# An encoder trunk on eight cores: attention with 64-row score matmuls and tiles of 128 keys by 512 queries

### What is the reference?

```python
q = q.reshape(B, S, 4, 2, 64)   # 4 heads, 2 maps each, 64 wide
k = k.reshape(B, S, 4, 2, 64)
v = v.reshape(B, S, 4, 128)
mask = key_chunk[None, :] <= q_chunk[:, None]      # chunks of 64 positions
s = einsum('bhmqd,bhmkd->bhmqk', qb, k) * 64 ** -0.5
p = softmax(where(mask, s, -inf))
a = p[:, :, 0] - lam * p[:, :, 1]                  # differential attention
o = einsum('bhqk,bhkd->bhqd', a, v)
o = rms_norm(o, subln_g) * (1.0 - lam_init)
y_a = o * silu(g_a)                                # then w_branch, merge, w_out
```

### What was edited?

Scores become tiles of 128 keys by 512 queries, 40 a head, each map in a bank of its own (banks 0 and 1, or 2 and 3), by two matmuls that contract over 64 rows each, the upper and the lower half. Q is kept once. The mask matmul has 64 rows a map instead of one row for both. The exponential takes both banks in one instruction. The outputs of four query tiles and two maps lie in banks 4 to 6, three to a bank. Items run on from head to head, and the units between tiles are spread evenly, still eight matmuls at a time. The root mean square moves from ScalarE to GpSimd (power of -0.5). The transposes of head 3 follow the first pooling unit. Ring loads and the buffers PTB (three of 2 x 512), ONB and RS are laid out anew.

```diff
-ITEMS = [(pos, qb, kt) for pos, qb in enumerate(QORDER) for kt in range(2 * qb + 2)]
+ITEMS = [(h, qb, kt, kt - 4 * qb) for h in range(4) for qb in range(4) for kt in range(4 * qb + 4)]
+NI = len(ITEMS) // 4
+def background(h):
+    te = [("TE", h - 1, 0), ("TE", h - 1, 1)] if h > 0 else []
+    qk = [("QK", h + 1, u) for u in range(8)] if h < 3 else []
+    return qk[:3] + te[:1] + qk[3:5] + te[1:] + qk[5:]
+def background_due(h, i):
+    n = 8 * len(background(h))
+    return min(n, n * (i + 1) // (NI - 3) // 8 * 8)
+def o_place(j, m):
+    a = 2 * j + m
+    return 4 + a // 3, (a % 3) * 130
...
+        def scores(g):
+            h, qb, kt, r = ITEMS[g]
+            c0 = 128 * max(r, 0)
+            b0 = 2 * (g % 2)
...
+            open_bank(("S", l, g), b0 + 1)
+            for m in range(2):
+                rows = slice(64 * m, 64 * m + 64)
+                ins = pe.matmul(out=PS[:, b0 + m, c0:512], lhsT=M.QK[rows, h % 2, 1, kt * 128:(kt + 1) * 128],
+                                rhs=M.QK[rows, h % 2, 0, qb * 512 + c0:(qb + 1) * 512],
+                                start=True, stop=(r < 0), skip_group_check=True)
+            if r >= 0:
+                for m in range(2):
+                    rows = slice(64 * m, 64 * m + 64)
+                    ins = pe.matmul(out=PS[:, b0 + m, c0:c0 + 64], lhsT=M.MA[rows, :], rhs=M.MB[rows, :],
+                                    start=False, stop=True, skip_group_check=True)
+            filled(ins, ("S", l, g))
+        def weighted(g):
+            h, qb, kt, r = ITEMS[g]
+            wait_drained(("S", l, g))
+            for j in range(max(r, 0), 4):
+                for m in range(2):
+                    b, c = o_place(j, m)
+                    first = kt == 0 and c == 0
+                    if first:
+                        open_bank(("O", l, h, qb, b), b)
+                    ins = pe.matmul(out=PS[:, b, c:c + 130], lhsT=M.PTB[:, g % 3, m, j * 128:(j + 1) * 128],
+                                    rhs=M.VA[:, kt, h, 0:130], start=first, stop=(r == j), skip_group_check=True)
+                    if (r, j, m) in ((1, 1, 0), (2, 2, 1), (3, 3, 1)):
+                        filled(ins, ("O", l, h, qb, b))
...
+        scores(0)
+        scores(1)
+        for g in range(4 * NI):
+            h = g // NI
+            if g + 2 < 4 * NI:
+                scores(g + 2)
+            weighted(g)
+            for n in range(background_due(h, g % NI - 1) if g % NI else 0, background_due(h, g % NI)):
+                background_matmul(h, n)
...
+            if ui == 0:
+                for half in range(2):
+                    for u in range(8):
+                        te_matmul(3, half, u)
...
+            drain(act.activation(out=M.PTB[:, g % 3, :, c0:512], in_=PS[:, b - 1:b + 1, c0:512], func=AF.Exp,
+                                 scale=0.125), b)
...
-        dve.memset(M.QK[64:128, :, 0, :], 0.0).then_inc(S.zero, 1)
-        dve.memset(M.QK[0:64, :, 1, :], 0.0).then_inc(S.zero, 1)
...
         def onb(h):
-            dve.wait_ge(S.osq, 4 * l + h + 1)
-            step(dve.reciprocal(out=ST2[:, 32:48], in_=ST2[:, 16:32]))
-            stepped()
+            dve.wait_ge(S.orstd, 4 * l + h + 1)
...
+        def o_out(h, qb, j, free):
...
+            stepped()
+            step(dve.tensor_scalar(out=M.T1[:], in0=PS[:, b1, c1:c1 + 128], scalar1=M.RS[:, 2 * j + 1:2 * j + 2],
+                                   scalar2=ST[:, 8:9], op0=ALU.mult, op1=ALU.mult))
+            stepped()
+            ins = dve.scalar_tensor_tensor(out=M.OUN[:, tt, :], in0=PS[:, b0, c0:c0 + 128], scalar=M.RS[:, 2 * j:2 * j + 1],
+                                           in1=M.T1[:], op0=ALU.mult, op1=ALU.add)
+            if free is None:
+                step(ins)
+                stepped()
+            else:
+                drain(ins, free)
+                wait_drained(("O", l, h, qb, free))
...
+            dve.scalar_tensor_tensor(out=M.JO[:], in0=M.OUN[:, tt, :], scalar=1.0, in1=M.OUN[:, tt, :],
+                                     op0=ALU.mult, op1=ALU.mult, accum_out=ST2[:, tt:tt + 1]).then_inc(S.oss, 1)
...
         for h in range(4):
+            if h > 0:
+                onb(h - 1)
+            for i in range(NI):
+                _, qb, kt, r = ITEMS[h * NI + i]
+                if r == 1:
+                    weights_recip(h, qb, 4, 3)
+                    o_out(h, qb, 0, None)
+                elif r == 2:
+                    weights_recip(h, qb, 5, 3)
+                    o_out(h, qb, 1, 4)
+                    o_out(h, qb, 2, 5)
+                elif r == 3:
+                    weights_recip(h, qb, 6, 2)
+                    o_out(h, qb, 3, 6)
...
+            pool.wait_ge(S.oss, 64 * l + 16 * (h + 1))
+            pool.tensor_scalar(out=M.OR[:, 0, :], in0=M.ST2[:, 0:16], scalar1=1.0 / 128, scalar2=EPS, op0=ALU.mult,
+                               op1=ALU.add).then_inc(S.oms, 1)
+            pool.wait_ge(S.oms, 4 * l + h + 1)
+            pool.tensor_tensor(out=M.OR[:, 1, :], in0=M.OR[:, 0, :], in1=M.NHALF[:], op=ALU.pow).then_inc(S.orstd, 1)
```

More of the change, by code:

```diff
@@ L19 @@
 NPP = 33
-QORDER = (7, 0, 6, 1, 5, 2, 4, 3)
 NP = 16 + 1040
@@ L90, in build @@
     M.rcnt_d = din("rcnt", [128, 4, 16])
-    M.mask_a_d = din("mask_a", [1, 128])
-    M.mask_b_d = din("mask_b", [1, 128])
+    M.mask_a_d = din("mask_a", [128, 128])
+    M.mask_b_d = din("mask_b", [128, 64])
     M.y_d = nc.dram_tensor("y", [T, D], F32, kind="ExternalOutput").ap()
@@ L108, in build @@
     M.JL = sb("JL", [128, 2, 64], F32)
-    M.MA = sb("MA", [1, 128], BF16)
-    M.MB = sb("MB", [1, 128], BF16)
+    M.MA = sb("MA", [128, 128], BF16)
+    M.MB = sb("MB", [128, 64], BF16)
+    M.NHALF = sb("NHALF", [128, 16], F32)
+    M.OR = sb("OR", [128, 2, 16], F32)
     M.PS = nc.alloc_psum_tensor("PS", [128, 8, 512], F32)
@@ L114, in build @@
     with tmp("LAMV", [128, 4, 64], F32) as M.LAMV, tmp("VA", [128, NT, 4, 130], BF16) as M.VA, \
-            tmp("QK", [128, 2, 3, T], BF16) as M.QK:
+            tmp("OUN", [128, NT, 128], F32) as M.OUN, tmp("PTB", [128, 3, 2, 512], BF16) as M.PTB, \
+            tmp("QK", [128, 2, 2, T], BF16) as M.QK:
+        with tmp("RS", [128, 8], F32) as M.RS, tmp("T1", [128, 128], F32) as M.T1, tmp("JO", [128, 128], F32) as M.JO:
+            pass
         with tmp("XS", [128, 2, D], BF16) as M.XS, tmp("JA", [128, D], BF16) as M.JA:
[L117 to L120, removed]
             pass
@@ L124, in build @@
                 tmp("WB", [128, NP], F32) as M.WB, tmp("PL", [128, 2, 1024], BF16) as M.PL, \
-                tmp("T16", [128, 16], F32) as M.T16, tmp("TMPB", [128, 2, 512], BF16) as M.TMPB:
+                tmp("T16", [128, 16], F32) as M.T16, tmp("TMPB", [128, 2, 512], BF16) as M.TMPB, \
+                tmp("ONB", [128, NT, 128], BF16) as M.ONB:
             pass
@@ L148, in build @@
     S.drained = [sem(f"bank_drained{b}") for b in range(8)]
-    S.lam_exp, S.ss, S.sq, S.osq = sem("lam_exp"), sem("x_squares"), sem("x_roots"), sem("o_roots")
+    S.lam_exp, S.ss, S.sq = sem("lam_exp"), sem("x_squares"), sem("x_roots")
     S.ssq, S.vn, S.pss, S.psq = sem("sgu_roots"), sem("sgu_scaled"), sem("out_squares"), sem("out_roots")
@@ L156, in build @@
     S.pssum, S.xd, S.swz = sem("out_sums"), sem("x_upper_done"), sem("sw_masked")
+    S.nhalf, S.oms, S.orstd = sem("minus_half_set"), sem("o_mean_squares"), sem("o_rstd")
     S.yb, S.ycp, S.m0, S.mg, S.xp = sem("yb_done"), sem("yc_gated"), sem("m0_done"), sem("mg_done"), sem("x_lower_done")
@@ L250, in pe_program, with qk_matmul @@
         holder = {}
-        def qk_unit(h, u, b):
+        def qk_matmul(h, u, k, b):
+            if u == 0 and k == 0:
+                holder["W"] = k8(weights(l, f"QK{h}"), 256)
+            key = ("QK", l, h, u)
+            if k == 0:
+                open_bank(key, b)
+            col0, tb = (u // 4) * 128, u % 4
+            ins = pe.matmul(out=PS[:, b, :], lhsT=holder["W"][:, k, col0:col0 + 128],
+                            rhs=HT[:, k, tb * 512:(tb + 1) * 512], start=(k == 0), stop=(k == 7))
+            if k == 7:
+                filled(ins, key)
+            if u == 7 and k == 7:
+                last_use[(l, f"QK{h}")] = key
@@ L253, in qk_unit, with te_matmul @@
+        def te_matmul(h, half, u):
+            key = ("TE", l, h, half)
             if u == 0:
-                holder["W"] = k8(weights(l, f"QK{h}"), 256)
-            proj_fm(holder["W"], (u // 4) * 128, u % 4, ("QK", l, h, u), b)
+                pe.wait_ge(S.onb, 4 * l + h + 1)
+                open_bank(key, 7)
+            ins = pe.transpose(out=PS[:, 7, :].bitcast(BF16)[:, u * 128:(u + 1) * 128], in_=M.ONB[:, half * 8 + u, :],
+                               identity=M.IDENT[:])
             if u == 7:
-                last_use[(l, f"QK{h}")] = ("QK", l, h, 7)
+                filled(ins, key)
@@ new lines, in background_matmul @@
+        def background_matmul(h, n):
+            kind, hh, u = background(h)[n // 8]
```

(125 more changed lines are left out.)

### What does the profiler show before the change?

How to read it: one execution, slowest core, us unless ns; L and a number is a source line. 1 busy time by engine, 2 the same in 40 slices (tenths; PEclk the granted TensorE clock), 3 DMA queues, 4 the chain that set the end, 5 groups by cost and what they waited for, 6 DMA issues and landing times.

```text
span 1689.2 us, 27782 instructions; the slowest of 8 cores (1673.2 to 1689.2 us)
## 1 busy us (share of the span) xinstructions
PE 1483.7 (88%) x8976; PEld 771.3 (46%) x9120; DVE 759.5 (45%) x1490; ACT 755.4 (45%) x1350; POOL 338.8 (20%) x297
## 2 busy tenths in 40 slices
PE   2899899879897999999838998998798979999997
PEld 1345566644443444444324465566343434444443
DVE  4424545466364224422644145554653642253225
ACT  6226676845453223222362366768453522232223
POOL 1000000004033333333300000000140423333343
PEclk9899999989998999999958999999899989999999
DMA  8321220201411544543330201110023123446442
GB/s 242 56 26 14 26 26 2 27 1 15 83 29 29 85 69 67 84 85 59 46 60 15 30 8 27 26 17 11 1 33 64 29 40 74 81 116 122 84 78 101
DMA packets 43354, 88.14 MB, mean 52 GB/s; under 512 B 2256, under 2 KB 33744, under 8 KB 39120
## 3 DMA queue, kind: packets, MB, share of 16 engines
q0 software_dynamic: 36592, 65.57, 25.4%
q1 hardware_dynamic: 6336, 20.12, 3.4%
q10 hardware_dynamic: 288, 0.66, 0.1%
HBM read 143.53 MB, written 8.39 MB: 90 GB/s over the span
## 4 chain that ended last, share of the span: by engine, by line
PE 74%; issue 9%; DVE 9%; DMA 3%; ACT 3%; DVEq 1%; SPq 0%; POOL 0%; ACTq 0%; POOLq 0%
PE PS L203 20%; PE PS L409 19%; PE PS L419 9%; PE PS L310 9%; PE PS L210 7%; PE PS L282 6%; DVE OT L863 2%; DMA RING<-w_c 1%; DMA X<-x 1%; PE PS L286 1%; DVE XS L661 1%; PE PS L233 1%; PE PS L433 1%; DVE VN L808 1%; DVE OUN L724 1%
## 5 line engine op out<-in xcount | busy, mean ns | idle before, releaser
L203 PE MATMUL PS<-HT,RING 128*128 128x512 bf16 x1718 | 395.8, 383 | 27.1 <-DVE YA L692 13.2
L409 PE MATMUL PS<-HT,RING 128*128 128x512 bf16 x1508 | 349.1, 386 | 11.4 <-DMA RING<-w_c 5.1
L494 ACT ACTIVATE PTB<-PS 128x512 bf16<-128x512 f32 x576 | 291.8, 580 | 125.9 <-PE PS L282 107.6
L845 DVE TENSOR_TENSOR M<-PS,GT 128x512 f32<-128x512 f32 x192 | 132.4, 691 | 376.3 <-PE PS L419 279.1
L583 ACT ACTIVATE GT<-PS,VPP 128x512 bf16<-128x512 f32 x192 | 131.5, 687 | 354.5 <-PE PS L409 354.4
L203 PEld LDWEIGHTS PS<-HT,RING 128*128 128x128 bf16 x1792 | 173.5, 99 | 224.4 <-issue 33.9
L409 PEld LDWEIGHTS PS<-HT,RING 128*128 128x128 bf16 x1536 | 152.3, 99 | 198.3 <-issue 23.5
L310 PE MATMUL PS<-VA,PTB 128*128 128x130 bf16 x2176 | 220.3, 222 | 21.1 <-ACT PTB L494 11.7
L282 PE MATMUL PS<-QK 128*128 128x256 bf16 (+1 forms) x1152 | 211.0, 269 | 0.0
L310 PEld LDWEIGHTS PS<-VA,PTB 128*128 128x128 bf16 x2176 | 142.9, 98 | 80.4 <-issue 38.8
L951 POOL TENSOR_TENSOR M<-M 128x512 f32<-128x512 f32 x64 | 80.7, 1261 | 288.2 <-DVE M L845 288.2
(11 more groups left out here) (107 smaller groups left out, 1420.8 us busy)
## 6 DMA issues: line engine op xcount, KB each, us to landing
RING<-w_c POOLq DMA_DIRECT2D x32, 1152.0 KB, 10.0
RING<-w_in_p POOLq DMA_DIRECT2D x14, 1024.0 KB, 11.6
X<-x SPq DMA_DIRECT2D x16, 512.0 KB, 14.1
RING<-w_out_p POOLq DMA_DIRECT2D x8, 1024.0 KB, 10.8
y<-X SPq DMA_DIRECT2D x16, 512.0 KB, 3.0
RING<-w_in_p POOLq DMA_DIRECT2D x8, 512.0 KB, 8.2
GREP<-post_g_rep SPq DMA_DIRECT2D x2, 512.0 KB, 4.1
GREP<-pre_g_rep ACTq DMA_DIRECT2D x1, 512.0 KB, 6.1
```

What stands on the lines that cost most here:

```text
L203: ins = pe.matmul(out=PS[:, b, :], lhsT=W[:, k, col0:col0 + 128], rhs=HT[:, k, tb * 512:(tb + 1) * 512], start=(k == 0), stop=(k == 7))
L409: ins = pe.matmul(out=PS[:, b, :], lhsT=W[:, (n * 8 + k) * 128:(n * 8 + k + 1) * 128], rhs=HT[:, k, tb * 512:(tb + 1) * 512], start=(k == ...
L494: drain(act.activation(out=M.PTB[:, i % 4, :, c0:256], in_=Sb[:, :, c0:256], func=AF.Exp, scale=0.125), b)
L845: drain(dve.tensor_tensor(out=(M.M0, M.M1, M.M1)[n][:], in0=PS[:, b, :], in1=M.GT[:, n, :], op=ALU.mult), b)
```

### How long did it take before?

| | value |
|---|---|
| median of 3 runs | 1689.17 us (1686.23 to 1805.9) |
| profiled execution, own time | 1690.26 us |
| its span, slowest core | 1689.2 us (cores 1673.2 to 1689.2) |
| granted TensorE clock, mean of a core | 0.954 to 0.961 of full speed |
| busy: TensorE / VectorE / ScalarE / GpSimd | 1483.7 / 759.5 / 755.4 / 338.8 us |
| chain that ended last | TensorE 74%, issue 9%, VectorE 9%, DMA 3%, ScalarE 3% |

### Did it help?

The edit cost 4.6% of the run time.

The changed kernel takes 1766.29 us (median of 10 runs) against 1687.89 us for the kernel before (10 runs on the same chips). The ratio is 1.0462, 95% interval 1.045 to 1.0473: it is 4.6% slower. The profiled execution has spans of 1751.7 to 1766.0 us, and its granted TensorE clock is 0.914 to 0.920 of full speed where it was 0.954 to 0.961. In some executions of every kernel the cores of one die ran at a lower granted clock and took longer; the ratios, and all times and differences from here on, are of the other executions (medians 1687.8 us before, 1764.9 us after).

What follows compares the result with a forecast made beforehand. In attention TensorE, the busier, and ScalarE take turns, the chain of waits ending on both. Net saving 25 + 45 + 10 + 5 - 30 = 55 us, 10 more if the halves overlap fully: about 1628 us, range 1580 to 1680.

Steps and rivals of the forecast that it cites:

- full overlap of the halves: Attention's two 64-row score matmuls on different halves of the rows: 10 us more saved if they overlap fully.
- The exponentials get cheaper by 25 us: ScalarE in attention: exponentials per head fall from 36.5 to 33.4 us with larger tiles, 25 us over eight heads.
- ScalarE's idle time of 125.9 us shrinks by 45: Idle before attention's exponentials: two tiles ahead, now about 1.9 us of ScalarE work, nearly cover a projection unit; 45 us saved.
- The halves overlap in part: Attention's two 64-row score matmuls, on different halves of the rows, should overlap at least in part; counted within the 45 us.
- The last transposes move behind projections, 10 us saved: Last transposes of each layer: moved behind projections, they save some 10 us over two layers from waits of 8.2 and 6.6 us.
- The drain of the single banks costs 15 us (0.4 us a block), and the head starts 15 us: Attention's output banks: VectorE's serial drain, mostly hidden, costs 0.4 us at 32 blocks and 3 us at 6 head starts.
- The rival that the forecast named: Attention's block ends: serial drain bare, some 3.8 us at 32 blocks, 120 us, about 1730 us; slower by over 2%: 0.12.

### Why was the prediction wrong?

The forecast was 1628 us, faster; the kernel became slower, 1766 us. **The main cause: the output banks of attention, which were two pairs in turn, became one set of three, and each is given back behind a serial chain on VectorE. TensorE stands there, 93.3 us in all instead of 7.5, and its granted clock falls with the stands, from 0.98 to 0.84 in attention.** Freeing each bank by one copy, and combining the maps from the copy, with the copies ahead of the wait for GpSimd at head starts, took 98 us off, down to 1667 us. All else of the change stayed in place in that run, the evenly spread units and the mask matmuls of 64 rows among it, so together that costs nothing net. Taking the second pair of banks away from the kernel before took it from 1688 to 1884 us. Both directions agree.

Step by step, with all sums over both layers. (The forecast's own terms add up to 1634 us, and to 1624 with full overlap of the halves; 1628 lies between.)

- **The exponentials get cheaper by 25 us.** Right in kind, a little too large: ScalarE's busy time there fell by 18.6 us, from 291.8 to 273.2. It bought nothing of itself, as ScalarE was not what set the end.
- **ScalarE's idle time of 125.9 us shrinks by 45, because two tiles ahead are now twice the work.** This step failed. The idle time rose to 237.0 us, and even with the banks freed early it was 138.9. Between stands ScalarE stood 1.58 us after a projection unit where it had stood 1.59. The two tiles were never in hand. Between units TensorE gained only 0.06 us a tile on ScalarE (0.88 against 0.94), and after some four tiles in the first three heads comes a unit of 1.9 us, so over the mix TensorE was the slower one. Idle time of ScalarE was a mark of TensorE's load, not a store to draw on. A tile of 1024 columns took TensorE 0.88 us where the same work had taken 0.90.
- **The halves overlap in part.** They do: a pair of 512 columns is followed by the next group after 0.32 us, where two 128x512 matmuls in a row take 0.43. But in front of the weighted sums' first load there is an idle gap of 0.23 us, and full rows have none there in the steady stretch. Contracting over all 128 rows instead changed the time by -7 us as the kernel stood, and by +4 us, with intervals that overlap, once most stands were gone. The Trainium skill ("TensorE: Matmul & The Clock Gate", section "Part 3: Packing small matmuls — row/col tiling") says that a weight load overlaps matmuls in flight only when the row group differs. For the load of all 128 rows behind the two halves the trace agrees, 0.23 us late. For full rows behind full rows it does not: with full-row scores the next tile's first load starts at 176.26 us, while the weighted sums before it run until 176.48. The measurement decides: of loads of all 128 rows the sentence fits here only those behind the 64-row halves.
- **The last transposes move behind projections, 10 us saved.** Failed where it was forecast: before these transposes TensorE waited 24.7 us (14.4 for VectorE to gate the first transposes into YA, 10.3 for the scaled head in ONB) where it had waited 19.5 (3.1 and 16.4). The scaled head is ready earlier, but the output of the first transposes now comes in VectorE's program after a whole pooling unit. The stages behind attention grew by 3 and 4 us. The forecast also counted waits for YA of 6.6 us a layer to this place; they lay inside attention, 13.2 us in front of the projections, and those are gone, so that the waits of both kinds together fell by 8 us.
- **The drain of the single banks costs 15 us (0.4 us a block), and the head starts 15 us.** This is the step that decided it. It took the stand to be hidden by the two tiles of scores that ScalarE was to have in hand. They were not there, and they could not have helped: it is TensorE that waits, and everything behind it in its program waits too. The stands came to 93.3 us. Of these 22 us are the first stands of the six head starts, near their estimate; the other 71 us are 2.2 us for each of 32 blocks. Replacing the power of GpSimd, 2.9 us each, by a multiplication gave 24 us back, and 78.9 us of stands remained.
- **Nothing was charged for the clock.** Every term was priced at the durations of a clock near 1.0. The matmuls of attention took 412 us of busy time as changed and 366 with the banks freed early, the same instructions, at 0.84 and at 0.94 to 0.96; that is 46 of the 103 us that lie between the two in attention, in the main by the clock.

The rival that the forecast named, the drain laid bare at each of 32 blocks, had the right mechanism: it gave 120 us of stands and 1730 us. The stands were smaller, 93.3 us, and the clock, which it did not price, made up for it and more. The chain's length was worked out from rows; that something hides it was only assumed.

The change without its fault is worth a little: with early release the kernel is 1.3% faster than before. What of these 22 us is due to the larger tiles, and what to the fewer and cheaper mask matmul groups, no run separates. That the clock also falls with stands where there is no 64-row form is shown by the kernel before with a single pair of banks (0.87 to 0.89, from 0.98); why full rows held 0.90 at the same stands where halves held 0.84 is open.

### What carries over to other kernels?

When a larger tile takes the second set of accumulation banks, write down when each bank comes free: the operations from the last matmul into it to the one that frees it, those of the other banks ahead of it in the same queue, and every wait in between. TensorE works in order and stood here for what was left of that, 93.3 us, and paid a second time in its clock. One copy out of PSUM that frees the bank, with the arithmetic behind it, was cheap even though it added work: 47 us of VectorE's time for 98 us of the kernel's. Idle time of the engine that feeds on TensorE is no slack if TensorE is the one that is late.

### What did the runs show of the hardware?

- The granted clock was lower where TensorE stood often and briefly. In the changed kernel 76 stands of 1.2 us on average (the longest 5.0) came with 0.84 in attention; without most of them it was 0.94 to 0.96. The Trainium skill ("TensorE: Matmul & The Clock Gate", section "A second HAM failure mode: psum-queue depth-cycling") describes, for another kernel, frequent micro-idles between matmul groups with which the clock swings between its two levels. The traces agree: in the changed kernel the same pair of score matmuls takes 0.39 us at a granted clock of 1.00 and, behind three stands, 0.61 us at 0.50.
- A power of -0.5 over 128x16 elements takes GpSimd 2.9 us, 23.4 us for eight, where the scale and add on the same elements takes 0.20 us. VectorE copied 128x390 elements out of PSUM in 0.55 us (1.5 us for the three banks of a block, the last with 128x260).
- Two 64-row matmuls of 512 columns on different halves took 0.32 us to the next group, with the weight loader idle for the last 0.23 us of it; two of full rows took 0.43 us without such a gap. Over the kernel with early release the two forms came out within 4 us of each other (1667.0 and 1670.7 us).
